# Token slots ahead of the order of experts, and the token selection by halves, in the routing of an expert layer

## What was changed

VectorE finishes the slots first. The operations of the order of the experts (`end`, `done_by`, `order_of`, `order_in`, `E_ORD`) and the second half's shifted slots (`slot_on`) come after the selection matrices of half 0, and the register reads on VectorE come all together behind half 1. The event `P` is given for each half and block of tokens, and a pick takes its four products block by block. TensorE's static products of step 0 come ahead of both picks of half 1. ScalarE copies its rows of slabs 0 and 1 each ahead of its reads of expert numbers. Six of the 24 filling products behind the counts are left out.

```diff
-                keep_warm(bank(6, ("idle",)), 24)
+                keep_warm(bank(6, ("idle",)), 18)
...
-                w.wait_ge(L.at(("P", half), ("rowl", c)))
-                for n, (x, tb) in enumerate(itertools.product((HH_, HL_), range(2))):
+                w.wait_ge(L.at(("rowl", c)))
+                for n, (tb, x) in enumerate(itertools.product(range(2), (HH_, HL_))):
+                    w.wait_ge(L.at(("P", half, tb)))
...
+            static_up(0, range(4))
             pick(0, 1, 6)
-            static_up(0, range(4))
             pick(1, 1, 7)
...
+            rows_in(0)
             for j in (12, 13, 14):
                 know(j)
             copies(0, (12, 13, 14))
-            rows_in(0)
+            rows_in(1)
             for j in (8, 9, 10):
                 know(j)
             copies(0, (8, 9, 10))
-            rows_in(1)
...
-            tt(end, start, tiles, ALU.add)
...
-            tt(done_by, row(end), E_J..., ALU.is_le)
...
-            e.reduce_sum(order_of..., done_by, AX)
...
-            scaled(order_in, order_of, 15.0, ALU.min)
...
-            copy(E_ORD, order_in, "ord")
             then()
-            scaled(slot_on, slot_of, -512.0, ALU.add)
...
             for half, s in ((0, slot_of), (1, slot_on)):
                 n = slice(512 * half, 512 * half + 512)
-                if half:
-                    then()
                 for tb in range(2):
                     scaled(E_P1[tb][:, n], E_IOTA, s[:, 0, tb:tb + 1], ALU.is_equal)
-                if half:
-                    know(2)
                 then()
                 for tb in range(2):
                     stt(E_P[tb][:, n], E_IOTA, s[:, 1, tb:tb + 1], E_P1[tb][:, n].bitcast(F32), ALU.is_equal, ALU.add,
-                        ("P", half))
-                know(*((3, 4, 5, 6, 7, 11) if half else (0, 1)))
+                        ("P", half, tb))
+                if half == 0:
+                    tt(end, start, tiles, ALU.add)
+                    scaled(slot_on, slot_of, -512.0, ALU.add)
+                    then()
+                    tt(done_by, row(end), E_J..., ALU.is_le)
+                    then()
+                    e.reduce_sum(order_of..., done_by, AX)
+                    then()
+                    scaled(order_in, order_of, 15.0, ALU.min)
+                    then()
+                    copy(E_ORD, order_in, "ord")
+            know(*range(8), 11)
```

More of the change, by code:

```diff
@@ L3730, in moe @@
             stt(past, start, 32.0, E_D480, ALU.mult, ALU.add)
-            tt(end, start, tiles, ALU.add)
             then()
             tt(later, later, past.rearrange("p (t n) -> p t n", t=1).to_broadcast([128, 2, 16]), ALU.mult)
-            tt(done_by, row(end), E_J.rearrange("p (a n) -> p a n", n=1).to_broadcast([128, 16, 16]), ALU.is_le)
             then()
             tt(slots, later, there, ALU.add)
-            e.reduce_sum(order_of.rearrange("p (n k) -> p n k", k=1), done_by, AX).then_inc(*done())
             then()
             tt(which, E_G2, slots.rearrange("p (g t) n -> p g t n", g=1).to_broadcast([128, 2, 2, 16]), ALU.mult)
-            scaled(order_in, order_of, 15.0, ALU.min)
             then()
             e.reduce_sum(slot_of.rearrange("p g (t n) -> p g t n", n=1), which, AX).then_inc(*done())
-            copy(E_ORD, order_in, "ord")
             then()
-            scaled(slot_on, slot_of, -512.0, ALU.add)
             experts = {}
@@ L3764, in moe @@
                     stt(E_P[tb][:, n], E_IOTA, s[:, 1, tb:tb + 1], E_P1[tb][:, n].bitcast(F32), ALU.is_equal, ALU.add,
-                        ("P", half))
-                know(*((3, 4, 5, 6, 7, 11) if half else (0, 1)))
+                        ("P", half, tb))
[3 more added lines that the diff above has]
+                    then()
+                    tt(done_by, row(end), E_J.rearrange("p (a n) -> p a n", n=1).to_broadcast([128, 16, 16]), ALU.is_le)
+                    then()
+                    e.reduce_sum(order_of.rearrange("p (n k) -> p n k", k=1), done_by, AX).then_inc(*done())
+                    then()
[3 more added lines that the diff above has]
+            know(*range(8), 11)
             def late_0():
```

## What the kernel has to compute

```python
g_prob = softmax((ht @ w_router_group) + b_router_group)
p_group, g_sel = lax.top_k(g_prob, 1)
e_logit = ((ht @ w_router_expert) + b_router_expert).reshape(T, 4, 4)[arange(T), g_sel[:, 0]]
top_val, top_idx = lax.top_k(e_logit, 2)
w_top = softmax(top_val) * p_group
expert_id = g_sel * 4 + top_idx
combine = sum(one_hot(expert_id, 16) * w_top[..., None], axis=1)
for e in range(16):
    hid = silu(ht @ w_expert_gate[e]) * (ht @ w_expert_up[e])
    y = y + combine[:, e:e + 1] * (hid @ w_expert_down[e])
```

## Where the time went without the edit

| | |
|---|---|
| Time, median of 3 runs | 2978.97 us (2977.14 to 2979.65) |
| Span of the profiled execution, first to last instruction | 2975.7 us |
| Busy: TensorE, VectorE, ScalarE | 98%, 69%, 42% of the span |
| Chain that ended last: TensorE, VectorE, ScalarE, DMA | 85%, 7%, 4%, 2% |
| Mean DMA rate over the span | 216 GB/s |

### Profiler output for the unedited kernel

One profiled execution on the slowest core, in us unless ns is written; L12 is line 12 of the kernel. 1 busy time (PEld: TensorE's weight loads), 2 busy tenths in 40 slices (PEclk: granted clock), 3 DMA queues, 4 the chain that ended last, 5 costly groups with the idle time before them and its releaser, 6 DMA issues.

```text
span 2975.7 us, 44318 instructions
## 1 busy us (share of the span) xinstructions
PE 2912.3 (98%) x17290; PEld 2350.4 (79%) x17290; DVE 2067.5 (69%) x3926; ACT 1254.7 (42%) x2344; POOL 102.0 (3%) x188
## 2 busy tenths in 40 slices
PE   8999999999999999989999999999999999999989
PEld 6777778888888888878888888888888888885346
DVE  4576876778778875667666886677675678765455
ACT  4322323434442444352235555455444445543344
POOL 0000000000000000000000000000010120000000
PEclk9999999999999999999999999999999999999999
DMA  9778784345555554538636774645676453487998
GB/s 371 280 267 287 267 286 152 127 154 187 165 174 176 186 177 162 189 121 274 232 122 210 257 242 135 205 145 182 197 235 219 141 165 126 153 274 260 404 404 316
DMA packets 193201, 641.74 MB, mean 216 GB/s; under 512 B 21488, under 2 KB 36192, under 8 KB 192992
## 3 DMA queue, kind: packets, MB, share of 16 engines
q1 hardware_dynamic: 132080, 423.44, 41.1%
q10 hardware_dynamic: 58032, 207.12, 20.6%
q0 software_dynamic: 2880, 8.35, 0.9%
HBM read 624.15 MB, written 12.58 MB: 214 GB/s over the span
## 4 chain that ended last, share of the span: by engine, by line
PE 85%; DVE 7%; ACT 4%; DMA 2%; issue 1%; SPq 1%; DVEq 0%; ACTq 0%; POOL 0%; POOLq 0%
PE PS L519 15%; PE PS L515 11%; PE PS L517 9%; PE PS L518 9%; PE PS L651 7%; PE PS L653 7%; PE PS L652 7%; DMA AR<-e_w 2%; PE PS L814 2%; DVE WL L2465 2%; PE PS L1495 1%; PE PS L1464 1%; PE PS L1451 1%; PE PS L1145 1%; DVE AR L2445 1%
## 5 line engine op out<-in xcount | busy, mean ns | idle before, releaser
L519 PE MATMUL PS<-HT,WL 128*128 128x256 f32 (+1 forms) x2928 | 951.0, 325 | 0.0
L2465 DVE TENSOR_TENSOR WL<-WR,WH 128x1024 fp32r<-128x1024 f32 (+1 forms) x566 | 681.2, 1211 | 340.8 <-ACT WH L1597 339.7
L1597 ACT ACTIVATE WH<-WR 128x1024 fp32r<-128x1024 f32 (+1 forms) x566 | 586.6, 1047 | 629.1 <-PE PS L519 394.2
L519 PEld LDWEIGHTS PS<-HT,WL 128*128 128x128 f32 x2928 | 552.2, 189 | 47.4
L515 PE MATMUL PS<-HT,WH 128*128 128x512 f32 x1584 | 565.2, 400 | 9.0 <-DVE WL L2465 5.9
L517 PE MATMUL PS<-HT,WH 128*128 128x512 f32 (+1 forms) x1344 | 512.7, 381 | 8.1 <-DVE HT L2445 2.4
L518 PE MATMUL PS<-HT,WH 128*128 128x512 f32 (+1 forms) x1344 | 507.8, 378 | 0.0
L651 PE MATMUL PS<-WH,HT 128*128 128x512 f32 x1016 | 401.1, 395 | 3.6 <-DVE HT L2445 2.5
L653 PE MATMUL PS<-WH,HT 128*128 128x512 f32 x1016 | 396.3, 390 | 0.0
L652 PE MATMUL PS<-WL,HT 128*128 128x512 f32 x1016 | 395.7, 389 | 0.0
L515 PEld LDWEIGHTS PS<-HT,WH 128*128 128x128 f32 x1584 | 297.3, 188 | 89.2 <-issue 13.3
(11 more groups left out here) (488 smaller groups left out, 3563.4 us busy)
## 6 DMA issues: line engine op xcount, KB each, us to landing
WR<-ada_w SPq DMA_DIRECT2D x264, 512.0 KB, 4.6
AR<-e_w SPq DMA_DIRECT2D x88, 512.0 KB, 10.5
E_RING<-e_w SPq DMA_DIRECT2D x80, 512.0 KB, 10.3
WR<-m_vo ACTq DMA_DIRECT2D x64, 512.0 KB, 4.5
WR<-a_qz ACTq DMA_DIRECT2D x64, 512.0 KB, 4.7
WR<-n_m SPq DMA_DIRECT2D x64, 512.0 KB, 4.3
AR<-ada_p ACTq DMA_DIRECT2D x56, 512.0 KB, 6.3
AR<-ada_p SPq DMA_DIRECT2D x48, 512.0 KB, 7.9
```

Source lines behind the costliest of these rows:

```text
L519: return e.matmul(ps[:, 0:b - a], wl, HH_[:, c, a:b], start=False, stop=c == last)
L1597: e.activation(part_of(WH, s), place_of(plan["slot"][p])[:, 0:width(s)], ACT.Copy, scale=1.0).then_inc(*L.up(hi_done, ("hi", s)))
L2465: e.tensor_tensor(part_of(WL, s), place_of(plan["slot"][plan["split"][s]])[:, 0:width(s)], part_of(WH, s).bitcast(F32), ALU.subtract).then ...
```

## Measured

New time over old: 1.0016, so close to no change.

The changed kernel takes 2984.04 us (median of 21 runs, 2980.67 to 2987.22), the kernel before 2979.65 us (21 runs beside them): a ratio of 1.0016, with a 95% interval of 1.0010 to 1.0022. By the medians it is 4.4 us slower (4.8 us by the ratio), which is less than 0.2%. The profiled execution of the changed kernel took 2984.04 us, and its span is 2982.2 us.

What follows compares the result with a forecast made beforehand. VectorE's chain was taken to set the dynamic products' start, with the weight stream behind passing the delay on. The second half 0.25 us later and three reads at 1.6 us gave 2978.97 + 1.85, about 2980.8 us, range 2977.2 to 2984.4.

Steps and rivals of the forecast that it cites:

- What bounds the stretch: Start of the expert layer: TensorE's first dynamic products wait for VectorE's selections, nine reads, nine copies and second-half rows.
- The selections start about 1.0 us earlier, and it does not help: VectorE's first selection starts about 1.0 us earlier, helping first picks and static products, which do not set the end.
- The second half starts 0.25 us later: Between VectorE's halves: moved operations, 1.2 to 1.4 us in dependent steps, make the second half begin some 0.25 us later.
- Three more reads cost 1.6 us: On VectorE behind the selections: all nine reads follow instead of six, at 0.54 us each, so three more cost 1.6 us.
- VectorE's term: Delay of the dynamic products' start from VectorE's chain: 1.85 us later, near 2722.6.
- The products follow one another as before, so nearly all of 1.85 us arrives at the end: From the dynamic products on: products follow without a gap, so nearly all of the 1.85 us reaches the end.
- idle TensorE at half the clock: TensorE, idle some 5 us before the dynamic products, gets half the clock; about 2986 us, slower by over 0.2%, chance 0.07.
- the weight stream would lose as much again: In the half-clock case, the stream of expert weights loses as much again as TensorE, giving about 2986 us.
- The delay passes to the end through the weight stream: Expert weight stream at 409 GB/s: its one gap, 0.44 at 2740 to 2750, grows by the same delay.

Runs made afterwards that it cites:

- VectorE's part alone undone: Changed kernel with the order of the experts back ahead of the selections and three register reads back among them; ratio 1.0003 to the kernel before.
- second profile of the changed kernel: The changed kernel with the same code, run and profiled again; ratio 1.0016 to the kernel before.
- those with six reads: Changed kernel with six register reads on VectorE for nine, three dynamic tiles using another tile's number; ratio 1.0012 to the kernel before.
- six reads and a filled gap: Changed kernel with six register reads for nine and 14 filling products on TensorE ahead of the dynamic products; ratio 1.0002 to the kernel before.

## Afterwards

### Why the prediction was right in direction and wrong in size

The main cause: the changed kernel's first dynamic products start 2.61 us later, because nine register reads on VectorE follow the selections in one block; TensorE then waits 5.58 us, and the clock falls to half, so that the products take 6.05 us instead of 3.64 us. That is 5.0 us in the profile (24.66 us against 19.62 us from the count products, the four small products from which the slots are worked out, to the static products of step 1), and 4.4 us in the measured time. With VectorE's part alone undone the dynamic products start 16.20 us behind the count products, where they started before at 16.19 us, and the ratio is 1.0003.

- *What bounds the stretch.* I said that VectorE's chain, through selections, reads, copies and the second-half rows, sets the start of the dynamic products. This held: TensorE waited for those rows in every kernel that was run.
- *The selections start about 1.0 us earlier, and it does not help.* The first selection starts 1.1 us earlier, and the picks and static products are over sooner. They lengthen TensorE's wait: its work ahead of the dynamic products ends 2.2 us sooner, and these 2.2 us and the 2.6 us by which VectorE is later make the wait 5.58 us instead of 0.77 us. That the earlier end helped the clock to fall is likely, but no run parts it: with the nine reads put behind in the kernel before, and TensorE's order kept, TensorE waited 3.26 us and the clock held, in the one execution that was traced.
- *The second half starts 0.25 us later.* In the changed kernel its first operation starts 7.29 us behind the counts, before 7.02 us: 0.27 us later. Its second pair of operations, which no read precedes now, starts at 8.20 us, before at 8.06 us: 0.14 us of the delay is left.
- *Three more reads cost 1.6 us.* This term was too small: it measured 2.47 us. Counted from the start of that second pair, the reads behind it ended after 3.62 us before (six reads) and end after 6.09 us now (nine). I divided 3.2 us by six reads and got 0.54 us each; but the first and the last row that I used, at 2712.98 and 2716.03, are five reads apart, 0.61 us each, and with three reads left out of the changed kernel the products start 1.83 us earlier, which is 0.61 us again. The rest, some 0.6 us, is lost as the block gets under way: its first row lies 0.60 us behind the start of that pair, where it lay 0.39 us behind it, and 0.39 us of issue stand in it now. With the nine reads put behind the halves in the kernel before, and nothing else changed, the products start 2.26 us later. VectorE's term was 2.61 us, not 1.85 us.
- *The products follow one another as before, so nearly all of 1.85 us arrives at the end.* This is the step that failed, and the larger miss. I kept the products behind the wait at their old length. They ran at half the clock, and that cost 2.4 us. I had named this way, idle TensorE at half the clock, as the strongest one to slower by over 0.2%, with 2986 us as its end and a chance of 0.07. It came, in both traces of the changed kernel, but at a smaller price, so the time stayed within 0.2%, and that the forecast of within 0.2% held is no merit of its sum. With 22 filling products in the gap of the changed kernel the clock stayed at full and the next static products came 2.43 us earlier, while VectorE's chain was unchanged. I had added that the weight stream would lose as much again; the load that ends its gap moved by 5.06 us, no more than TensorE's products.
- *The delay passes to the end through the weight stream.* This held. The load that ends the stream's gap is issued 5.06 us later, and in each of the six other profiles it moved as the static products of step 1 did, within 0.05 us. Nearly all arrives: in the second profile of the changed kernel, and in those with six reads, with the reads alone put behind, and with six reads and a filled gap, these products came 4.55, 3.57, 2.26 and 0.77 us later than before, and the end of the program, counted from the count products, some 4.2, 2.9, 1.8 and 0.4 us later.

The Trainium skill, page "TensorE: Matmul & The Clock Gate", section "What's actually happening", says that TensorE's clock has two states, half and full, and that "the default state is throttled, and activity releases the throttle". The traces agree: behind the waits of 5.58, 5.55 and 3.73 us the granted clock stands at 0.50, and where the gap was filled it stands at 1.00. Behind the wait of 3.26 us it stood at 1.00 too.

The parts do not add up to the last tenth. The profile of the changed kernel ends 277.1 us behind the counts against 271.2 us before, 5.9 us later, and 1.6 us of that is another fall of the clock, told of below. Executions of one kernel scatter by 4 to 11 us, so the terms above are taken from stretches of the traces, one or two for each kernel. The times bear them out but do not part them: with the gap filled by 22 products the ratio is 1.0006 (0.9997 to 1.0015), which overlaps that of the changed kernel.

### What to carry to other kernels

An operation that is moved off the front of a chain has to be followed to the place where it lands: here the first selections gained 1.1 us on a path with slack, and reads that had been hidden among them came to stand on the path that sets the start. When a change lets TensorE finish early and then wait longer, price the work behind the wait at half the clock as well as at full; here a wait of 5.6 us cost 1.9 and 2.4 us beside its own length, and one of 3.7 us cost 2.8 us. Register reads on an engine's queue are worth spreading among its long operations, where they are partly hidden; here nine in one block cost 2.3 us more than six behind and three among the selections.

### What the runs showed of the hardware that I had not expected

A read of an expert number into a register of VectorE takes 0.61 us when one follows another, longer than a copy of 128x512 elements takes there (nine in 3.11 us, 0.35 us each).

Filling products bought time although they computed nothing. With 44 passes of them TensorE stayed at full clock, and the 32 passes behind took 3.64 us instead of 6.05 us.

In two of the profiles, that of the changed kernel and that with the gap filled by 22 products, the clock fell once more, 75 and 73 us behind the counts, 1 to 2 us behind 16 small products of 6 columns each. The chain of the changed kernel there:

```profile
2774.83 1.12 PE PS L1427 x4
...
2778.83 0.99 PE PS L1452 x8
2779.82 1.84 PE PS L1427 x4
2781.66 3.58 PE PS L1452 x24
```

A pick took 1.84 us there instead of 1.12 us, and the static products behind it 3.58 us instead of 2.71 us: 1.6 us in all. In the other six profiles, the second of the changed kernel among them, the same small products brought no fall there. What decides it is left open.
